# Storing expert results by an indirect scatter that skips free slots, with zero rows stored for every block beforehand

### Which function is being tuned?

```
out = 0
for e in range(32):
    hid = silu(x @ w_exp_gate[e]) * (x @ w_exp_up[e])
    out += combine[:, e] * (hid @ w_exp_down[e])
```

### What does the change do?

It has four parts.

1. During the prompt attention POOL stores zero rows for all 48 blocks of `expert_rows` and not only for the 24 last ones. These are 24 stores of two blocks each (before: 12). Store number n (from 0) waits for n units in `s_pv`, so the last waits for 23 of the 24. The V stores still come after them, and POOL still waits for all to land.
2. Before the rounds, a table `row_i` is made: for each slot its own row number in `expert_rows`, or that number plus 8192 when the slot is free. POOL makes one more iota, DVE four more small operations. The matmul that counts the members of each expert (L2006 before) waits for `row_i`.
3. In a round ACT no longer stores. POOL stores the block by an indirect DMA with a bounds check, which leaves out the rows of free slots. The store of block b-4 is issued right behind the gather of block b.
4. The stores of the last four blocks (19 to 22) come behind the last gather on POOL, and ahead of POOL's overflow loop.

The rows of free slots in `expert_rows` then hold the zeros of part 1. The diff, with the hunks that only declare tiles and semaphores cut:

```diff
-                    for b in range(ROUNDS + 1, NBLK, 2):
-
-                        pool.wait_ge(s_pv, (b - ROUNDS + 1) * NU // NBLK)
+                    for b in range(0, NBLK, 2):
+
+                        pool.wait_ge(s_pv, (b + 1) * NU // NBLK)
                         pool.dma_start(scratch["expert_rows"][b * P:(b + 2) * P, :].rearrange("(b p) d -> p b d", p=P),
                                        zeros.unsqueeze(1).to_broadcast([P, 2, D])).then_inc(s_zst, 16)
...
                     pool.wait_ge(s_vst, 16 * total)
-                    pool.wait_ge(s_zst, 16 * (OVB // 2))
+                    pool.wait_ge(s_zst, 16 * (NBLK // 2))
...
+                G.iota(slot_ids_i, pattern=[[P, ROUNDS]], base=0, channel_multiplier=1).then_inc(s_io6, 1)
...
                 gather(0)
+                def store(b):
+                    pool.wait_ge(s_dna, b + 1)
+                    pool.wait_ge(s_dnd, b + 1)
+                    if b == 0:
+                        pool.wait_ge(s_row, 1)
+                    G.indirect_dma_start(scratch["expert_rows"], bass.IndirectOffsetOnAxis(ap=row_i[:, b:b + 1], axis=0), y_e[b % 2], None,
+                                         bounds_check=NBLK * P - 1, oob_is_err=False).then_inc(s_yst[b % 2], 16)
+
                 for b in range(1, ROUNDS):
                     if b >= 2:
                         pool.wait_ge(s_tx, b - 1)
                     gather(b)
+                    if b >= 4:
+                        store(b - 4)
+                for b in range(ROUNDS - 4, ROUNDS):
+                    store(b)
                 pool.wait_ge(s_tx, ROUNDS - 1)
                 pool.wait_ge(s_ovr, 1)
                 turns = loop_turns(pool)
...
                 def members():
-                    pe.wait_ge(s_map, 2)
+                    pe.wait_ge(s_row, 1)
...
-                def store(b):
-                    act.wait_ge(s_dna, b + 1)
-                    act.wait_ge(s_dnd, b + 1)
-                    act.dma_start(scratch["expert_rows"][P * b:P * (b + 1), :], y_e[b % 2]).then_inc(s_yst[b % 2], 16)
-
                 copy_x(0)
                 for b in range(ROUNDS):
                     silu(b)
...
                     if b >= 1:
                         copy_down(b - 1)
-                        store(b - 1)
                 copy_down(ROUNDS - 1)
-                store(ROUNDS - 1)
...
-                dve.wait_ge(s_io6, 4)
+                dve.wait_ge(s_io6, 5)
+                c.step(dve, V.tensor_copy(slot_id[:, :], slot_ids_i))
...
                 V.tensor_tensor(w_slot[:, :], FOUND[:, ROUNDS:2 * ROUNDS], found0[:, ROUNDS:2 * ROUNDS], ALU.add).then_inc(s_map, 1)
+                tt(found0[:, 0:ROUNDS], found0[:, 0:ROUNDS], FOUND[:, 0:ROUNDS], ALU.add)
                 dve.wait_ge(s_map, 2)
+                c.step(dve, V.tensor_scalar(found0[:, 0:ROUNDS], found0[:, 0:ROUNDS], 0.0, float(NO_SLOT), ALU.is_ge, ALU.mult))
+                V.tensor_tensor(row_i[:, :], found0[:, 0:ROUNDS], slot_id[:, :], ALU.add).then_inc(s_row, 1)
```

More of the change, by code:

```diff
@@ L1669, in build @@
         w_slot = sb("weight_of_slot", [P, ROUNDS])
+        row_i = sb("row_of_slot", [P, ROUNDS], I32)
+        slot_id = sb("slot_id", [P, ROUNDS])
         tok_ov = sb("token_of_overflow", [P, OVB], I32)
@@ L1733, in build @@
         ids_i = take(NT).bitcast(I32)
+        slot_ids_i = take(ROUNDS).bitcast(I32)
         assert at[0] <= 4096, at
@@ L1761, in build @@
                                              sem("slot_tokens_in_psum"), sem("slot_tokens_ready"))
+        s_row = sem("rows_of_slots_ready")
         s_ovb, s_ovm, s_blk, s_ovr = (sem("overflow_batch_ready"), sem("overflow_batch_in_psum"), sem("blocks_ready"),
```

### What did one profiled run look like?

The page is one execution under the profiler, slowest core; times in us unless marked ns, Lnnn a source line. Parts: engine busy times, 40 slices in busy tenths (PEclk is TensorE's granted clock), DMA queues, the critical chain, the costliest instruction groups (busy, mean ns, idle before and its releaser), DMA issues. The chain is left out here.

```text
span 1771.9 us, 20297 instructions
## 1 busy us (share of the span) xinstructions
PE 1565.6 (88%) x8505; PEld 1043.0 (59%) x8505; DVE 505.8 (29%) x1045; ACT 279.2 (16%) x648; POOL 113.0 (6%) x113
## 2 busy tenths in 40 slices
PE   3899999999899969999987998999994899999940
PEld 1656669889687646766665666667884233233210
DVE  2500001100542561005415412443354241111107
ACT  3200000000543201111123011001111111111103
POOL 0000000000120310000010000000000100000014
PEclk9999999999765979889966559999995899999975
DMA  9133242200551323114103002832006699999948
GB/s 326 58 105 109 72 142 84 65 13 1 209 208 38 116 92 98 56 40 146 41 9 51 1 4 96 293 95 95 31 36 207 218 356 376 374 367 368 322 153 241
DMA packets 185645, 253.18 MB, mean 143 GB/s; under 512 B 22457, under 2 KB 159305, under 8 KB 185538
## 3 DMA queue, kind: packets, MB, share of 16 engines
q1 hardware_dynamic: 157186, 186.52, 32.1%
q0 software_dynamic: 10560, 33.50, 5.7%
q10 hardware_dynamic: 17808, 31.86, 4.9%
HBM read 204.96 MB, written 49.63 MB: 144 GB/s over the span
## 5 line engine op out<-in xcount | busy, mean ns | idle before, releaser
L935 PE MATMUL psum<-h_t,ring 128*128 128x352 f32 x768 | 247.8, 484 | 5.1 <-PEq L592 2.7
L935 PEld LDWEIGHTS psum<-h_t,ring 128*128 128x128 f32 x768 | 152.5, 201 | 91.0 <-issue 15.4
L335 PE MATMUL psum<-h_t,ring 128*128 128x352 f32 x576 | 173.4, 463 | 3.6 <-DVE h_t L542 3.6
L353 PE MATMUL psum<-ring,h_t 128*128 128x256 f32 (+1 forms) x720 | 171.8, 397 | 0.0
L353 PEld LDWEIGHTS psum<-ring,h_t 128*128 128x128 f32 (+1 forms) x720 | 155.0, 284 | 12.9 <-issue 2.4
L335 PEld LDWEIGHTS psum<-h_t,ring 128*128 128x128 f32 x576 | 109.7, 191 | 66.0 <-DVE h_t L542 3.6
L1889 PE MATMUL psum<-ring,big 128*128 128x256 f32 (+1 forms) x576 | 125.9, 379 | 2.2 <-PEq L1586 2.2
L1889 PEld LDWEIGHTS psum<-ring,big 128*128 128x128 f32 (+1 forms) x576 | 103.6, 181 | 22.4 <-issue 3.0
L1971 PE MATMUL psum<-ring,u_rows 128*32 128x512 f32 x576 | 106.7, 631 | 7.3 <-DMA ring<-in_w_exp_up 4.3
L1971 PE MATMUL psum<-w_gate_up,u_rows 128*32 128x512 f32 x608 | 105.3, 618 | 7.5 <-DMA ring<-in_w_exp_up 4.3
L1993 PE MATMUL psum<-big 128*32 128x512 f32 x736 | 83.7, 595 | 0.8 <-DVE big L2367 0.8
(11 more groups left out here) (446 smaller groups left out, 1860.3 us busy)
## 6 DMA issues: line engine op xcount, KB each, us to landing
big<-in_w_exp_down SPq DMA_DIRECT2D x32, 1024.0 KB, 9.8
ring<-in_w_ada SPq DMA_DIRECT2D x24, 1024.0 KB, 7.4
w_gate_up<-in_w_exp_gate SPq DMA_DIRECT2D x13, 1024.0 KB, 12.0
w_gate_up<-in_w_exp_up SPq DMA_DIRECT2D x13, 1024.0 KB, 15.3
ring<-in_w_exp_gate SPq DMA_DIRECT2D x13, 1024.0 KB, 12.4
ring<-in_w_exp_up SPq DMA_DIRECT2D x13, 1024.0 KB, 15.1
tmp_expert_rows<-ring POOLq DMA_DIRECT2D x12, 1024.0 KB, 4.4
ring<-in_w_in SPq DMA_DIRECT2D x11, 1024.0 KB, 8.7
```

Of the source, the lines that this page charges most:

```text
L335: m = nc.tensor.matmul(bank[(e + j) % NB][:, 0:CW], w[:, k, c * P:(c + 1) * P], ht3[:, k, j * CW:(j + 1) * CW], start=(k == 0), stop=(k == ...
L353: m = nc.tensor.matmul(bank[e % NB][0:rows_of(t), 0:WB], lhs, w[:, k, :], start=(k == 0), stop=(k == KT - 1))
L935: m = T_.matmul(bank[4 + u % 4][:, 0:CW], w_[:, k, c0:c0 + P], ht3[:, k, j * CW:(j + 1) * CW], start=(k == 0), stop=(k == KT - 1))
```

### How fast was the old version?

| | |
|---|---|
| median of 3 runs | 1766.27 us |
| the profiled execution, its own time | 1773.71 us |
| its span, first to last instruction | 1771.9 us |
| PE busy | 1565.6 us (88%) |
| DVE busy | 505.8 us (29%) |
| ACT busy | 279.2 us (16%) |
| POOL busy | 113.0 us (6%) |
| mean granted TensorE clock | 0.872 of full speed |
| read from HBM, written to HBM | 204.96 MB, 49.63 MB |

### What happened to the run time?

New time over old: 1.0047, so close to no change.

The kernel after the change takes 1780.64 us (median of 20 runs, 1761.94 to 1786.97), the kernel before 1770.57 us on the same chip (20 runs, 1761.11 to 1777.92). The ratio is 1.0047, 95% interval [1.0025, 1.0069]: slower by 8.3 us, with an interval from 4.4 to 12.2. The forecast was +8.5 us (1774.8 us on the median shown before the change). The profiled execution took 1786.97 us, its span is 1785.2 us at a mean granted clock of 0.869.

A forecast was written before the change was run, and what follows sets the result against it. PE is busy 88% of the span; in the expert rounds saturated DMA makes it wait for weights, elsewhere instruction order decides. 6.6 + 0 - 6 + 7.9 = 8.5 us on 1766.27 gives 1774.8 us (+0.48%), range 1765 to 1782.

The forecast's parts named there:

- The end of the attention: Prompt attention's end: V stores queued behind POOL's later last zero store delay the next block by 6.6 us, ends 5 and 8.
- the next block begins some 0.4 us after that: Attention's end: last V store lands at 575.5, next block begins at 575.9 instead of 569.29.
- The rounds: Expert rounds: leaving out free rows, 2.83 MB in the saturated stretch, returns 6 us, ends 7.7 and 0.
- nearer to the even split: Rounds: reason for taking 6 us between 0 and 7.7; gathers already omit these rows, yet DMA share is 1.06.
- The milder value: Rounds: by the skill's swizzle rule the least relieved DMA engine saves 3.7 us; the total would be +10.8.
- Rival (a): Rounds: the scatter gives nothing back, last engine keeps its rows or left-out rows cost the same; +14.5 us, chance 0.20.
- rival (b): Rounds: weights come in time, facing one other queue instead of two, and PE's stalls go; -11.5 us, chance 0.06.
- The entry of the loop: Overflow loop: its gather waits behind the last scatter, 7.0 us plus 0.9 for slower transposes; 7.9 us, ends 7 and 11.
- The terms of nothing: Zero-store traffic under the attention, row table, POOL's 23 hidden store issues and freeing of result buffers: each cost 0.
- if the stores delayed the attention rows: Prompt attention: proviso to costing the 12.6 MB of zeros at nothing; four output buffers would still cover 16 us.
- rival (c): Rounds: indirect stores land too late to free result buffers, 20 rounds each lose perhaps 1 us; +34 us, chance 0.04.

The follow-up runs named there:

- e5: e4, but the stores of blocks 0 to 18 leave out every fourth row of each 128; rounds 313.1 us in one execution.
- e3: Changed kernel with zero stores in the attention's first half and ACT storing the last four blocks whole; 1762.72 us against 1767.23 before, ratio 0.9995.
- e4: e3, but POOL's indirect stores also write the rows of free slots; 1776.97 us against 1767.23 before, ratio 1.0044, rounds 316.9 us.
- e6: e4, but blocks 0 to 18 leave out four runs of 8 rows in each 128; rounds 317.6 us in one execution.
- e8: e4, but POOL's stores of blocks 0 to 18 are plain instead of indirect; 1773.46 us in one execution, rounds 316.3 us.
- e9: e4, but no row of blocks 0 to 18 is stored; 1748.38 us in one execution, rounds 298.5 us.
- e11: e3, but every odd expert fills its slots from the end; 1763.74 us against 1769.93 before, ratio 0.9975, rounds 310.4 us.
- e10: The kernel before, unchanged, profiled a second time; rounds 316.8 us, where the first profile had 319.2.
- e1: Changed kernel, but its zero stores wait for half as many units, so they end in the attention's first half; 1773.07 us against 1767.23 before, ratio 1.0038.
- e2: Changed kernel, but ACT stores the last four blocks whole with plain stores; 1773.67 us against 1767.23 before, ratio 1.0011.
- e12: e3 run again on the chip that also runs e11; 1766.30 us against 1769.93 before, ratio 1.0001.
- e7: Changed kernel, but the zero rows go out as 12 stores of four blocks instead of 24 of two; 1778.05 us in one execution.

### Why was the prediction right or wrong?

The time and the sign came out as forecast, but each of the three terms had another size than forecast: two made the kernel slower than I had said, one less slow. That the sum still fits is in part luck.

**The end of the attention: +9.5 us, forecast 6.6, ends 5 and 8.** The mechanism and the last V store's start were right (0.3 us off), and so was the landing, 3.2 us. The step that failed is "the next block begins some 0.4 us after that": POOL runs its drain between its last wait and the end of the block, 3.32 us with 40 transfers. In the trace of before the drain lies some 50 us ahead of the block's end and costs nothing, and the views used don't show the instruction. The price of putting POOL last in a block is order, landing and drain.

**The rounds: -3.9 us, forecast -6, ends -7.7 and 0.** The left-out bytes were right to the row. The choice within the ends, "nearer to the even split", came out too high, by 2.1 us if the gain is 3.9 us and by nothing if it is the 6.3 us of the first two profiles. The milder value worked out beside it, 3.7 us, comes close to 3.9, but e5 speaks against its reason, as said below. Rival (a), no gain, falls: e3 is 3.9 us faster in the rounds than e4, which differs only in storing the free rows. The reason behind it, that a relieved engine may not be the one that ends last, is borne out in part by e6. e4 and e8 show nothing for the store's form and queue, so rival (b)'s reason, two queues and not three, falls, and e9 shows that even without any store of 19 blocks PE still waits 3.5 us. e5 against e6 shows that the place of a row counts. That the least relieved engine alone sets the time isn't shown: by it e5 should have gained 6.7 us and e11 another 5, and they gained 3.8 and 2.6, and e5 no more than the change itself with 20 rows on that engine for 38. I had also read the 19.2 us of stalls off one execution; the second had 2.4 us less in the rounds.

**The entry of the loop: +6.4 us, forecast 7.9, ends 7 and 11.** PE starts 5.9 us later relative to the last copy and the transposes take 0.9 us more, as said; 0.3 us came back in the gate and up products behind them (9.54 us for 9.80). That the longer transposes belong to the wait, as the prediction had it, isn't so: they took 1.97 us in e10 too, where PE doesn't wait for the gather, so the +0.9 was luck; the whole of 6.4 us is taken from the time of the loop's store (26.55 for 20.14 us after the last copy). The landing was 4.1 us (4.2 forecast). The term was too large by what I placed behind the last store: the loop's gather starts 2.20 us after that store's start, where 1.00 + 2.24 had been added, since POOL gets its loop counts ready while it issues.

**The terms of nothing.** The 12.6 MB under the attention cost nothing where the change put them: 121.6 us against 121.7 and 120.9. The clause "if the stores delayed the attention rows" became true only in my own repair, where the same bytes stand in half the time. The row table, the 23 more issues of POOL and the freeing of the buffers don't show above the scatter; rival (c) never came near.

**The sum.** 9.5 - 3.9 + 6.4 is +12.0 us (+9.6 with a gain of 6.3 in the rounds). The same stage values, with 4.4 us for early zeros, against the measured ratios (in us of 1767 to 1770):

| kernel | by stages | measured, 95% |
|---|---|---|
| after | +12.0 | +8.3 [4.4, 12.2] |
| e1 | 6.4 - 3.9 + 4.4 = +6.9 | +6.7 [1.6, 11.7] |
| e2 | 9.5 - 3.9 = +5.6 | +1.9 [-2.5, 6.5] |
| e3 | -3.9 + 4.4 = +0.5 | -0.9 [-6.7, 4.8] |
| e12 | +0.5 | +0.2 [-6.7, 6.9] |
| e4 | +4.4 | +7.8 [3.4, 12.2] |
| e11 | -3.9 - 2.6 + 4.4 = -2.1 | -4.4 [-10.1, 1.1] |

All lie inside, but the intervals are wide, and the stage values come from single profiles, so this is no proof of any one term. For the kernel after it is only just inside: part of the 12 us may not be paid, and I don't know which. If the 2.7 us by which e4's loop was shorter in its profile were lasting, e4 would lie outside (+1.7). The forecast's closeness (+8.5) owes something to errors that cancel: the attention's end came out 2.9 us dearer and the rounds 2.1 us poorer than forecast, the loop 1.5 us cheaper, and the measured total lies 3.7 us below the sum of the stages.

**What stays open.** Why a freed row returns less than its share of the rate (e5 and e11), and whether zeros that end some units before the attention does, without the crowding of the first half, would keep both the 9.5 us and the 4.4 us. That version wasn't tried; by the stages such a kernel would be 3.9 us faster than before, or 6.5 with e11's slots, an estimate. V stores put ahead of the last zero stores weren't tried either. That would not save all: the last zero store would still start at 563.0, and with 4.4 us to landing, 3.3 us of drain and 0.3 us the next block would begin near 571.0, an estimate, some 2 us late.

### What carries over to other kernels?

Side work on an engine is free while that engine ends its block early; once its last item waits for the block's end, everything queued behind it counts, its landing and the engine's own drain too. Moving such work to the front isn't free either: look at what else lands there. When bytes are taken out of a saturated stretch, ask which of the DMA engines they are taken from, and take the even split as an upper end only.

### What did the runs show of the hardware?

- Where POOL's transfers had landed before, its drain at the end of a block grew by 0.08 us with each transfer that it had issued in the block, from 1.37 us for 16 to 3.90 us for 47. Twelve transfers of 2 MB in place of 24 of 1 MB took it from 3.32 to 2.34 us (e7).
- The 128 KB V stores landed in 3.1 to 4.7 us behind a zero store of 1 MB on the same queue (after), in 5.7 to 7.5 us behind one of 2 MB (e7), and in 10.3 to 11.7 us behind 1 MB stores that stood close together (e1).
- An indirect store of 128 rows occupies POOL for about 1.0 us (median 1.01), as a gather does (1.00 before). Rows out of bounds move nothing; the queue's line of the profile leaves them out of its count (54.46 MB after), the HBM line doesn't (62.21 MB).
- Two executions of the kernel before differed by 2.4 us in the rounds (319.2 and 316.8 us), and the same matmuls of the gates took 794.1 to 806.1 us over 14 executions.
